# PE sums the squares, a 128-partition tail, and another order of the weight units in a hybrid attention block

### What does this kernel compute?

```python
s_c, s_cc = silu(c), silu(c_ctx)
shift, scale, gate = split(s_c @ w_ada + b_ada)          # w_ada: 2048 x 6144
h   = rmsnorm(x, norm_g) * (1 + scale) + shift           # 512 tokens
h_c = rmsnorm(ctx, norm_g) * (1 + scale_c) + shift_c     # 256 context tokens
z = h @ w_in + b_in     # c_q c_kv k_pe gate_a q_s k_s v_s gate_b mg_a mg_b
a = latent_attention(c_q, c_kv, k_pe)                    # 8 heads, rank 512, all 768 keys
b = windowed_attention(q_s, k_s, v_s, sink)              # 16 heads, 4 kv heads, |i-j| <= 128, and context
y = sigmoid(mg_a) * ((a * silu(gate_a)) @ w_branch_a) + sigmoid(mg_b) * ((b * silu(gate_b)) @ w_branch_b)
return rmsnorm(x + gate * (y @ w_out), final_g)
```

### What was edited?

It has three parts. (1) The squares of x are summed over the feature tiles by PE, which accumulates `ones` times each squared tile in PSUM ahead of all weight units; before, DVE added the tiles and PE multiplied their sum once. ACT writes the squares into four buffers (two before). (2) Two `gate` units of modulation and two `gb` units follow each unit of `ks` and `vs`; the `ga` units come after `qs`, and `gate` units no longer stand between the `mg` chunks. `cq` comes before the last of the first four gate chunks. PSUM banks are given by `BANK`, and splits and stages are planned anew. (3) The output projection uses two halves of 256 columns on partitions 0 to 63 and 64 to 127, so residual, squares and last norm run on 128 partitions; PE adds the sums of squares of the two halves (`twins`); ACT loads the table of the root earlier, takes half of the last scaling, and stores that half.

```diff
 for _n in range(4):
+    STREAM += [("cq", 0, a) for a in range(8) if _n == 3]
     STREAM += [("gate", _n, a) for a in range(4)] + [("kpe", 0, 0)] * (_n == 0)
-STREAM += [("cq", 0, a) for a in range(8)]
 for _n in range(8):
     STREAM += [("ks", 0, _n) if _n < 4 else ("vs", 0, _n - 4)]
-    STREAM += [(("gb", "ga")[_n // 4], _n // 2 % 2, 4 * (_n % 2) + a) for a in range(4)]
+    STREAM += [("gate", 4 + _n // 2, 2 * (_n % 2) + a) for a in range(2)]
+    STREAM += [("gb", _n // 4, 2 * (_n % 4) + a) for a in range(2)]
     if 4 <= _n < 7:
         STREAM += [("uq", _n - 4, a) for a in range(2)]
-for _kind, _chunks, _units in (("qs", range(2), 8), ("mg", range(8), 8), ("wb", range(4), 4),
+for _kind, _chunks, _units in (("qs", range(2), 8), ("ga", range(2), 8), ("mg", range(8), 8), ("wb", range(4), 4),
                                ("wa", range(4), 4), ("wo", range(4), 8)):
     for c in _chunks:
         STREAM += [(_kind, c, a) for a in range(_units)]
-        if _kind == "mg" and c in (1, 3, 5, 6):
-            STREAM += [("gate", 4 + (1, 3, 5, 6).index(c), a) for a in range(4)]
...
-CHUNK_NO = {x: i for i, x in enumerate(CHUNKS)}
+BESIDE = [x for x in CHUNKS if x[0] == "gb" or x[0] == "gate" and x[1] > 3]
+TURN = [i - CHUNKS.index(("qs", 0)) * (i >= CHUNKS.index(("qs", 0))) for i in range(len(CHUNKS))]
+BANK = {x: (6 if x[0] == "gate" else 7) if x in BESIDE else 6 + i % 2 for i, x in zip(TURN, CHUNKS)}
+BEFORE = {x: [y for y in CHUNKS[:i] if BANK[y] == BANK[x]][-1:] for i, x in enumerate(CHUNKS)}
...
-for _k in range(KT):
-    plan(_k // 4, "square", _k)
-plan(5, "rms")
+plan(0, "rms")
...
-        plan(_l, "gate_z", GATED_NO[_x], act=2, dve=1)
-        if _x[0] != "mg":
+        plan(_l, "gate_z", GATED_NO[_x], act=2, dve=_x[0] != "gb")
+        if _x[0] == "gb":
+            plan(_l + 1, "gate_T", GATED_NO[_x], act=1, dve=1)
+        elif _x[0] == "ga":
             plan(_l + 3, "gate_T", GATED_NO[_x], act=1, dve=2)
...
-        ... else _u - 3 * (STREAM[_u][0] == "ks") + 2 * (STREAM[_u][0] == "kpe"), "split", _u)
+        ... else _u - 6 * (STREAM[_u][0] == "ks") + 2 * (STREAM[_u][0] == "kpe"), "split", _u)
...
+    plan(last_unit("wo", _n) + 6 * (_n < 3), "y_sum", _n)
...
 # PE
+            pe.wait_ge(const_made, 1)
+            for k in range(KT):
+                pe.wait_ge(squared, k + 1)
+                mm(ps[:, 0, :], ones[:, :], sq[:, k % SQS, 0:N], start=k == 0, stop=k == KT - 1)
+                mm(ps[:, 1, 0:CTX], ones[:, :], sq[:, k % SQS, N:TOK], start=k == 0, stop=k == KT - 1).then_inc(sq_summed, 1)
...
-                    if stage == "rms":
-
-                        pe.wait_ge(sq_added, KT)
-                        pe.wait_ge(const_made, 1)
-                        mm(ps[:, 0, :], ones[:, :], sq_sum[:, 0:N], start=True, stop=True)
-                        mm(ps[:, 1, 0:CTX], ones[:, :], sq_sum[:, N:TOK], start=True, stop=True).then_inc(sq_summed, 1)
...
+                        for half in range(2):
+                            col = k % 2 * N + half * HALF
+                            ins_ = mm(ps[OWN * half:OWN * half + OWN, bank, 0:HALF], m_F[:, k, :], raw[:, slot(u), col:col + HALF],
+                                      start=k == 0, stop=k == KT - 1)
...
+                    elif stage == "y_sum":
+                        pe.wait_ge(y_sq, i + 1)
+                        pe.wait_ge(late_in, 48)
+                        mm(ps[:, 0, 0:1], twins[:, :], out_ms[:, i:i + 1], start=i == 0, stop=i == 3).then_inc(y_sum, 1)
 # ACT
+            for k in range(KT):
+                act.wait_ge(x_in[k // 4], 32)
+                if k >= SQS:
+                    act.wait_ge(sq_summed, k - SQS + 1)
+                act.activation(sq[:, k % SQS, 0:REST], x_rest[:, k, :], ACT.Square)
+                act.activation(sq[:, k % SQS, REST:TOK], x_main[:, k, :], ACT.Square).then_inc(squared, 1)
...
-            act.wait_ge(y_sum, 1)
-            act.activation(out_ms[:, 4:5], out_ms[:, 4:5], ACT.Sqrt, scale=1.0 / D, bias=eps_c[0:OWN]).then_inc(y_root, 1)
+            act.wait_ge(y_sum, 4)
+            act.activation(out_rstd, ps[:, 0, 0:1], ACT.Sqrt, scale=1.0 / D, bias=eps_c).then_inc(y_root, 1)
+            act.wait_ge(y_rstd, 1)
+            act.wait_ge(y_scaled, 1)
+            act.activation(x_own[:, 0:2, :], x_own[:, 0:2, :], ACT.Copy, scale=out_rstd).then_inc(y_copied, 1)
+            act.wait_ge(y_copied, 1)
+            act.dma_start(out_d[:, 0:2, :], x_own[:, 0:2, :]).then_inc(stored, 16)
 # DVE
-                            tt(sq_sum[:, :], sq_sum[:, :], sq[:, i % 2, :], ALU.add).then_inc(sq_added, 1)
...
-                        edge(tt(y_add[:, 0, :], ps[0:OWN, b, :], gate_bc[:, cols], ALU.mult))
-                        tt(y_add[:, 1, :], ps[64:P, b, :], gate_bc[:, cols], ALU.mult).then_inc(y_read, 1)
+                        tt(y_out[:, :], ps[:, b, 0:HALF], gate_bc[:, i, :], ALU.mult).then_inc(y_read, 1)
                         dve.wait_ge(y_read, i + 1)
-                        n = edge(tt(x_own[:, cols], x_own[:, cols], y_add[:, 0, :], ALU.add))
-                        after(n)
-                        tt(x_own[:, cols], x_own[:, cols], y_add[:, 1, :], ALU.add).then_inc(y_added, 1)
+                        tt(x_own[:, i, :], x_own[:, i, :], y_out[:, :], ALU.add).then_inc(y_added, 1)
+                        if i == 2:
+
+                            dve.wait_ge(y_sq, 2)
+                            tt(x_own[:, 0:2, :], x_own[:, 0:2, :], fin_g[:, 0:2, :], ALU.mult).then_inc(y_scaled, 1)
...
-            for i in range(4):
-                cols = slice(i * N, i * N + N)
-                stt(x_own[:, cols], x_own[:, cols], out_ms[:, 4:5], fin_g[:, cols], ALU.mult, ALU.mult).then_inc(y_final, 1)
+            stt(x_own[:, 2:4, :], x_own[:, 2:4, :], out_rstd, fin_g[:, 2:4, :], ALU.mult, ALU.mult).then_inc(y_final, 1)
```

More of the change, by code:

```diff
@@ L146 @@
         plan(_l, "row", ROW_NO[_x])
-        plan(_l + 1 + (_x[0] == "gate"), "row_out", ROW_NO[_x])
+        plan(_l + 1 + (_x[0] == "gate" and _x[1] != 3), "row_out", ROW_NO[_x])
     elif _x[0] in ("gb", "ga", "mg"):
-        plan(_l, "gate_z", GATED_NO[_x], act=2, dve=1)
-        if _x[0] != "mg":
+        plan(_l, "gate_z", GATED_NO[_x], act=2, dve=_x[0] != "gb")
+        if _x[0] == "gb":
+            plan(_l + 1, "gate_T", GATED_NO[_x], act=1, dve=1)
+        elif _x[0] == "ga":
             plan(_l + 3, "gate_T", GATED_NO[_x], act=1, dve=2)
@@ L164 @@
     elif is_kv(_u):
-        plan(max(v for v in range(_u) if is_kv(v)) + 1 if STREAM[_u][2] or STREAM[_u][0] == "vs" else _u - 3 * (STREAM[_u][0] == "ks") + 2 * (STREAM[_u][0] == "kpe"), "split", _u)
+        plan(max(v for v in range(_u) if is_kv(v)) + 1 if STREAM[_u][2] or STREAM[_u][0] == "vs" else _u - 6 * (STREAM[_u][0] == "ks") + 2 * (STREAM[_u][0] == "kpe"), "split", _u)
 _l = piece_step(PIECES * 8 - 1)
@@ L246 @@
 WS = 2
+SQS = 4
 RAWS, MORE_RAWS = 12, 16
@@ L300, in build @@
         own = at("own", 74.75, [P, KT, OWN])
-        gate_bc = at("gate_bc", 74.75, [OWN, D])
+        gate_bc = at("gate_bc", 74.75, [P, 4, HALF])
         rest_hi = at("rest_hi", 82.75, [P, KT, REST], F32R)
@@ L332, in build @@
         pT_lo = at("pT_lo", 166.75, [P, KB_MLA, HEADS * OWN], F32R)
-        x_own = at("x_own", 98.75, [OWN, D])
-        fin_g = at("fin_g", 106.75, [OWN, D])
+        x_own = at("x_own", 98.75, [P, 4, HALF])
+        fin_g = at("fin_g", 106.75, [P, 4, HALF])
+        twins = at("twins", 110.75, [P, P])
+        y_out = at("y_out", 111.75, [P, HALF])
         y_add = at("y_add", 114.75, [OWN, 2, N])
@@ L338, in build @@
         B0 = 178.75
-        sq = at("sq", B0, [P, 2, TOK])
-        sq_sum = at("sq_sum", B0 + 6, [P, TOK])
-        rstd = at("rstd", B0 + 9, [P, TOK])
+        sq = at("sq", B0, [P, SQS, TOK])
+        rstd = at("rstd", B0 + 12, [P, TOK])
         ckv = at("ckv", B0, [P, KB_MLA, RANK])
@@ L387, in build @@
         row_sum = small[:, 237:239]
-        out_ms = small[0:OWN, 239:244]
+        out_ms = small[:, 239:243]
+        out_rstd = small[:, 243:244]
+        root = small[:, 244:245]
         silu_c = small[:, 196:228].rearrange("p (k v) -> p k v", v=2)
@@ L410, in build @@
         const_made, silu_exp, silu_made, silu_ready = sems("const_made silu_exp silu_made silu_ready")
[L411 removed]
+        squared, sq_summed, x_root, x_rstd, scale_ready = sems("squared sq_summed x_root x_rstd scale_ready")
         row_ready, col_ready, col_out, x_normed, rest_normed = sems("row_ready col_ready col_out x_normed rest_normed")
@@ L427, in build @@
             "mla_scores mla_negmax mla_exp mla_prob ckv_T_hi_done ckv_T_ready mla_lat lat_out")
-        gate_made, wb_read, wa_read, merged, y_read, y_added, y_sq, y_sum, y_root, y_final = sems(
-            "gate_made wb_read wa_read merged y_read y_added y_sq y_sum y_root y_final")
+        gate_made, wb_read, wa_read, merged, y_read, y_added, y_scaled, y_sq, y_sum, y_root, y_rstd, y_copied, y_final = sems(
```

(91 more changed lines are left out.)

2 lines of the change are left out of this document (1 added, 1 removed).

### What does the profiler show before the change?

How to read it: one execution, slowest core, us unless ns; L and a number is a source line. 1 busy time by engine, 2 the same in 40 slices (tenths; PEclk the granted TensorE clock), 3 DMA queues, 4 the chain that set the end, 5 groups by cost and what they waited for, 6 DMA issues and landing times.

```text
span 582.6 us, 9004 instructions; the slowest of 8 cores (570.4 to 582.6 us)
## 1 busy us (share of the span) xinstructions
PE 494.4 (85%) x2992; PEld 272.8 (47%) x2992; DVE 253.9 (44%) x428; ACT 125.1 (21%) x252; POOL 59.4 (10%) x69
## 2 busy tenths in 40 slices
PE   0064999999999899999998997899999998987761
PEld 0011666656668277667734553456655564321110
DVE  2637455555433421342365364854546006662113
ACT  2524222322321220211122142322132100000001
POOL 0003334444200120111100000000000000000000
PEclk9998899999999699999998798999999999999997
DMA  7999999999999589878999999998889999999991
GB/s 221 323 318 334 344 307 343 342 306 342 343 322 309 179 260 289 245 244 269 318 334 340 330 327 331 338 328 249 280 265 298 320 334 335 276 337 350 336 311 45
DMA packets 47819, 175.06 MB, mean 300 GB/s; under 512 B 5728, under 2 KB 6048, under 8 KB 46880
## 3 DMA queue, kind: packets, MB, share of 16 engines
q1 hardware_dynamic: 46128, 167.28, 88.4%
q10 hardware_dynamic: 1648, 7.21, 4.1%
HBM read 173.95 MB, written 0.52 MB: 299 GB/s over the span
## 4 chain that ended last, share of the span: by engine, by line
PE 68%; DMA 13%; DVE 7%; SPq 5%; issue 4%; ACT 2%; DVEq 0%; ACTq 0%; POOL 0%; POOLq 0%
PE ps L567 20%; PE ps L590 13%; DMA raw<-in_stream 11%; PE ps L551 7%; PE ps L615 5%; SPq L497 4%; PE ps L616 4%; PE ps L670 3%; PE ps L681 3%; PE ps L603 2%; PE ps L795 2%; DMA bias_bc<-in_bias_bc 2%; PE ps L723 2%; PE ps L815 1%; PE ps L653 1%
## 5 line engine op out<-in xcount | busy, mean ns | idle before, releaser
L567 PE MATMUL ps<-raw,own 128*64 128x512 f32 x480 | 123.1, 638 | 0.0
L551 PE MATMUL ps<-raw,small 128*2 128x256 f32 x768 | 57.5, 407 | 37.1 <-DMA raw<-in_stream 34.8
L567 PEld LDWEIGHTS ps<-raw,own 128*64 128x64 f32 x480 | 30.7, 143 | 50.2 <-issue 47.9
L590 PE MATMUL ps<-w,main_hi 128*128 128x512 f32 x160 | 53.7, 417 | 0.0
L567 PE MATMUL ps<-raw,m_F 128*64 128x512 f32 x128 | 34.5, 610 | 15.1 <-DMA raw<-in_stream 14.6
L523 POOL TENSOR_TENSOR w<-raw,w 128x448 fp32r<-128x448 f32 x17 | 27.0, 1591 | 176.8 <-ACT w L847 176.8
L551 PEld LDWEIGHTS ps<-raw,small 128*2 128x2 f32 x768 | 14.2, 84 | 65.9 <-issue 58.0
L1052 DVE TENSOR_TENSOR zT<-ps,bias_bc 64x512 f32<-64x512 f32 x15 | 10.2, 681 | 63.5 <-PE ps L567 43.1
L615 PE MATMUL ps<-main_hi,w 128*128 128x320 f32 x128 | 37.8, 318 | 0.0
L590 PEld LDWEIGHTS ps<-w,main_hi 128*128 128x128 f32 x160 | 27.9, 190 | 15.3 <-issue 10.8
L616 PE MATMUL ps<-main_hi,w 128*128 128x256 f32 x128 | 35.0, 281 | 0.0
(11 more groups left out here) (231 smaller groups left out, 785.3 us busy)
## 6 DMA issues: line engine op xcount, KB each, us to landing
raw<-in_stream SPq DMA_DIRECT2D x303, 512.0 KB, 13.3
x_main<-in_x_main SPq DMA_DIRECT2D x4, 1280.0 KB, 14.5
w_uk<-in_w_uk ACTq DMA_DIRECT2D x1, 2048.0 KB, 12.8
w_uv<-in_w_uv ACTq DMA_DIRECT2D x1, 2048.0 KB, 14.1
bias_bc<-in_bias_bc ACTq DMA_DIRECT2D x15, 128.0 KB, 7.5
x_rest<-in_x_rest SPq DMA_DIRECT2D x4, 256.0 KB, 17.3
turns<-in_turns SPq DMA_DIRECT2D x1, 512.0 KB, 13.5
kv_rows<-in_kv_rows SPq DMA_DIRECT2D x1, 512.0 KB, 12.6
```

The lines of the kernel that those rows point to most:

```text
L551: ins_ = mm(ps[32 * k:32 * k + 2, bank, 0:HALF], silu_c[:, 4 * a + k, :], raw[:, slot(u), k * HALF:k * HALF + HALF], start=a == 0, stop=a ...
L567: ins_ = mm(ps[row:row + OWN, bank, :], tokens[:, k, :], raw[:, slot(u), k % 2 * N:k % 2 * N + N], start=k < 2, stop=k >= 2 * UNITS_OF[kin ...
L590: ins_ = mm(ps[:, t, :], x, parts_of(u)[:, w_part, k % 2 * N:k % 2 * N + N], start=k == 0 and n == 0, stop=k == KT - 1 and n == 2)
```

### What were the times without the change?

| what | before |
|---|---|
| measured time, median of 2 runs | 625.48 us (618.76 to 632.21) |
| profiled execution: its own time | 584.12 us |
| profiled execution: span of the slowest core | 582.6 us |
| spans of the 8 cores | 570.4 to 582.6 us |
| PE, DVE, ACT, POOL busy | 494.4, 253.9, 125.1, 59.4 us |
| moved by DMA | 175.06 MB, mean 300 GB/s |

### Faster or slower?

The kernel now needs 0.93% more time.

| | before | after |
|---|---|---|
| median of the timed runs | 586.67 us (28 runs) | 591.1 us (29 runs) |
| ratio | | 1.0093, 95% interval 1.0064 to 1.0121 |
| profiled execution, its own time | 584.12 us | 587.72 us |
| span of the slowest core | 582.6 us (core 1) | 585.9 us (core 4) |

The kernel became slower by 0.9%. The two runs of before that gave 625 us were disturbed ones, in which the cores of one die get a lower clock; the other runs put it near 585 us, and ratios are taken from undisturbed runs.

The account below looks back on a forecast made before the run. Transfers were taken to bound the kernel until about 180 us and from 450 us, PE between. Unit exchange 2.5 + start 4 + tail 5.5 = 12 to 13 us of 584, 2.2%: 611 us from 625, range 567 to 622.

Parts of the forecast that it names:

- Start: Ahead of the weight units: PE adds squares while x arrives, sum at about 37 us instead of 44.4; some 4 us gained.
- The feared slower side: Sums of squares: PE stays at slow pace, 16 x 3.1 = 50 us, normalization 19 us late; about 636 us, slower 0.10.
- Tail: Output projection's end: fewer half-width passes, earlier table load, last scaling split over two engines; some 5 to 6 us gained.
- The failed step: Local keys and values: sixteen gate units replace sixteen own units where PE sets the pace; 7 us less.
- The other side of the exchange: Latent attention: own units replace gate units, twelve of sixteen where PE is the limit; about 4 to 5 us lost.
- The level: Whole kernel: the saving was applied to the measured 625 us, giving 611 us; from the profiled 584 us, 571.

### Why was the prediction wrong?

**What was said and what came.** The forecast was 12 to 13 us faster, 2.2%; the kernel became 0.9% slower (591.1 against 586.67 us). The main cause is the new order of the weight units. Without it, the new start (PE sums the squares) and the new tail (output projection on 128 partitions) alone made the kernel faster, ratio 0.9867 (0.9808 to 0.9926); the order alone made it slower, 1.0279 (1.0202 to 1.0356). From 0.9867 to 1.0093 it costs 2.3%, 13 us; whether it costs more on the kernel before, as 1.0279 suggests, the widths of the intervals leave open.

**Start: the sum was right, what gets through is not settled.** It was said that PE would add the squares while x arrives, that the sum would stand at 37 us instead of 44.4, and that 4 us would get through. It stood at 35.5 us; the first matmul of the latent keys came 7.2 us sooner and the first of the local keys 3.4 us sooner (medians of the cores: 59.0 to 51.8, 202.5 to 199.1). Between them PE waits 2.7 us for weights, and it now waits 3.35 us for the split of the first unit of local keys (at most 1.1 before), while the wait for the rotated key part (`kpe_f`) shrank by 1.3. The 3.4 us is one execution against one: in six kernels with the new start the local keys began at 199.1 to 203.4 us, in the two with the old one at 202.5 and 200.8. In the timed runs start and tail together gave 7.7 us of 583, with an interval of 4 to 11, and the tail is 4.6 of them. The feared slower side, PE at the slow pace throughout, did not come: only the first 512 columns took 2.05 us, the next 512 took 1.08.

**Tail: right in kind, sized a little high.** 5 to 6 us were said; from the last matmul of the output projection to the end it went from 11.6 to 7.0 us (means over the cores), 4.6 us.

**The failed step: "16 x 0.43 = 7 us less where PE sets the pace".** This step said that sixteen two-column modulation units in place of sixteen 64-token units shorten the stage of the local keys and values by 7 us. It priced the units by their dense cost and took PE's gapless 92 us in that stage as given. But the stage was gapless because of how chunks were spread over two PSUM banks and how far transposes and splits lay ahead of their use, and the new order changed both.

Both `gb` chunks (a chunk is the group of units summed in one bank) share bank 7. The second starts 1.0 us after the transposes that the first is gated by, and PE waits 3.93 us for DVE's `gate_F`; further waits are 1.7 us for a gate chunk's column result ahead of `qs`, and smaller ones. In sum there are 7.7 us of pauses, where there were none. The granted clock falls to 0.50 (three times on the slowest core), so the stage's mean is 0.945 and up to 5.5 us more are lost ((1 - 0.945) x 100.9). Not all of this belongs to the 7.7 us: the first of the three stretches follows the 3.35 us wait for the split of the first unit of local keys, which lies just ahead of the stage and is 3.35 us on every core with the new order and at most 1.1 us with the old.

The stage took 100.9 us and not 85. Even without pauses and at full clock the step's 7 us was too much: 100.9 - 7.7 - 5.5 = 87.7 us against 92.0 is 4.3 us less PE work. The step put at nothing the matmuls that turn a gate chunk's row into columns (`ps<-small,ada_rows`): 20 of them, 2.9 us, now stand in the stage, and none did before. So the stage became 8.9 us longer by 7.7 of pauses and 5.5 of clock, less 4.3 of work.

That it was the pauses and not the mixture of units was shown for most of it: with four gate or four `gb` units in turn behind the last four units of keys and values, at the same work, the stage took 94.6 us with 4.3 us of pauses and a mean clock of 0.967. The Trainium skill, "TensorE: Matmul & The Clock Gate", section "What's actually happening", says that the engine's default state is the throttled one and that activity lifts it; the trace agrees: the granted clock is 1.00 up to the 3.93 us pause and in it, 0.50 in 3.4 us behind it, and 1.00 again.

**The other side of the exchange: "4 to 5 us come back".** This said that 64-token units in place of twelve gate units lengthen the latent attention by that much. The work was about that, the waits were left out. The stretch from the first latent scores to the last latent values grew from 78.7 to 85.7 us (means of the cores), 7.0 us. Of these about 3.6 us are PE work, 1.8 us more pauses (2.2 to 4.0) and 1.7 us clock ((1 - 0.948) x 32.1 in the latent values). With the old stage of local keys and values kept and only the sixteen gate units taken out from between the `mg` chunks, the kernel went from ratio 0.9867 to 0.9999, 7.7 us; part of that may be a pause which that order has of its own. The term left out DVE. With the `mg` chunks 16 units later, the sigmoids of the merge fall among the splits of the transposed latent keys, as DVE's timeline of the kernel after shows, the last line being PE's:

```profile
440.86 0.95 DVE L1250 RECIPROCAL merge_lo<-e 128x128 f32<-128x128 f32 x1
441.73 0.63 DVE L1306 TENSOR_TENSOR ckv_T_lo<-ckv,ckv_T_hi 128x512 fp32r<-128x512 f32 x1
...
444.86 1.28 DVE L1306 TENSOR_TENSOR ckv_T_lo<-ckv,ckv_T_hi 128x512 fp32r<-128x512 f32 x2
...
446.40 0.77 PE L695 MATMUL ps<-pT_hi,ckv_T_hi 128*128 128x512 f32 x1 [2.55 <-DVE ckv_T_lo L1306]
```

In the kernel before, the splits are done first and the merge's reciprocals follow:

```profile
439.74 1.28 DVE L1280 TENSOR_TENSOR ckv_T_lo<-ckv,ckv_T_hi 128x512 fp32r<-128x512 f32 x2
...
443.75 0.95 DVE L1224 RECIPROCAL merge_hi<-e 128x128 f32<-128x128 f32 x1
```

PE now waits 2.55 us there instead of 0.99, and the latent values behind run at a mean clock of 0.95 instead of 1.00. That this is why 7.0 us came and not the 5.2 of twelve units (12 x 0.43) was read from the traces, not tried alone.

**The sum.** Of the order's 13 us, some 5.5 us (from ratio 0.9999 to 1.0093) belong to the new stage of local keys and values and up to 7.7 us to the latent attention, each known to a few microseconds only. The stage itself grew by 8.9 us; the windowed attention behind it, where the transfers are at 1.00, became 2.1 us shorter (92.4 to 90.3), which took some of it up.

**The level.** 611 us came from scaling a median of two runs, 625 us; 28 runs give 586.67 us. The profiled execution's 584 us was the better level, and it stood in the prediction only near the lower edge of the range. The range of 567 to 622 us held the time, its direction did not.

**What stays open.** With twelve `mg` units of the latent attention at half their columns, the profile showed the latent values at 28.3 us again, as before (28.3), but the timed ratio was 1.0084 (1.0041 to 1.0128), hardly below 1.0093; with four gate or four `gb` units in turn as well it was 1.002 (0.9976 to 1.0065). Both gained less than the traces of one execution let one expect, and why is not settled.

### What carries over to other kernels?

A stage in which an engine never pauses is bound by it only as long as every buffer handed back inside the stage has its slack; when its order is changed, price for each chunk when the accumulator it takes over is read out, and not only the cost of the units. A pause of this kind can cost twice, once as idle time and once in the clock behind it. Work moved out of one stage bound by an engine into another that the same engine bounds gains next to nothing (here 4.3 us less in one and 3.6 us more in the other), and it shifts what the vector engine does at each position as well.

### What did the runs show of the hardware?

- PE's granted clock fell to 0.50 behind pauses that were short: 3.4 us at 0.50 behind a pause of 3.93 us, and the latent values ran at a mean of 0.95 behind one of 2.55 us. It did not do so each time: with the gate units in a row behind `qs`, the same pause of 2.55 us was followed by 1.00 throughout the latent values on five cores and by a mean of 0.95 on three.
- Two-column modulation units cost half of a 64-token unit of the same 512 KB in dense work (0.48 against 0.91 us). Yet the transfers' share in the stage that got sixteen of them fell from 0.89 to 0.83: it was 0.55 around the 3.93 us pause and 0.44 in the slow stretch behind it, as the kernel hands a buffer of the ring to the next unit only when PE has used it.
- A square-and-sum over partitions by PE, 768 columns in 1.28 us a step (steps start at 17.29 and 18.57 us), kept up with the arrivals of x and took the sixteen additions from DVE.
